# Six weight tiles asked for early, stores moved to SyncE's queue, and one value tile moved behind the triangles, in a hybrid decoder layer

## The chip, the cores and the metric

The kernel runs on the 8 cores of one Trainium2 chip, one launch, without any exchange between the cores. The time is that of the slowest core in microseconds of device time. A profiled execution also gives, for each core, the span from its first to its last instruction and the mean granted clock of TensorE.

Engines are named as in the profile: PE is TensorE (PEld its weight loads), DVE VectorE, ACT ScalarE, POOL GpSimd, SP SyncE. SPq, ACTq and POOLq are the instructions with which these engines issue DMAs. SP's DMAs run on queue 1, ACT's on queue 10, the gathers of POOL on queue 0.

## The reference

One layer of a decoder, for a prompt of 1024 tokens and 8 sample tokens, all in float32:

- `h = rmsnorm(x)`; one projection `h @ w_in` gives queries, keys, values and forget gates of four attention heads, and q, k, v, a gate z and two scalars per head of four DeltaNet heads.
- DeltaNet: a causal convolution of width 4 and SiLU on q, k, v, l2 norm on q and k, then the gated delta rule in chunks of 64 (here 128): for each chunk the triangle `strict(beta * k k^T * decay)` is inverted, and the state S is carried from chunk to chunk. Its outputs are normed and multiplied by `silu(z)`.
- Attention: softmax of `q k^T / sqrt(128) + D[t] - D[s]` under a causal mask, D the running sum of the log forget gates. Each sample token attends to 1024 cached tokens, found through a page table.
- `h = x + mix @ w_o`, then `h + relu(rmsnorm(h) @ w_up)^2 @ w_down`, and a final norm. Keys, values, gates, convolution tail and state are returned too.

## The kernel before

Each core works on its own 128 prompt tokens and one sample token, but computes keys, values and the DeltaNet state for all 1024 prompt positions up to its own (positions not its own are zero). Activations lie transposed, features on the 128 partitions and 1026 tokens along the free side, in three groups of 342 (`G3`).

**The input projection** is 29 blocks of 128 output features, n = 0 to 28, each with a weight tile of 512 KB (`win[n]`, 1024 input features in 8 slices). Block 0 makes the gates, 1 to 4 the DeltaNet keys, 5 to 8 its values, 9 to 12 its queries, 13 to 16 the attention queries, 17 to 20 z, 21 to 28 keys and values of the attention. There are two kinds:

- *Long blocks* (0 to 8 and 21 to 28) cover all tokens. The weight is split into a high part (`hi_a`, made by ACT, `high_part`) and a low part (`lo_a`, by DVE for blocks 1 to 8, by POOL for 21 to 28, `low_part`), x into `act_hi` and `act_lo`, and each of the three groups takes 16 products with the high part (L1580, L1581) and 8 with the low part (L1585). PE waits for the low part before the first L1585 of a block.
- *Short blocks* (9 to 20, `own(n)`) cover only the core's own tokens: 8 products of float32 by 130 or 134 columns (L1572, 16 instructions in the profile), straight from the raw weight and `x_own`, which is the sum of the two parts of x.

**Weight buffers.** `raw_a` is a ring of three tiles. `spare_a` has four tiles in the space of the four split tiles, which the short blocks don't use. `SPARE` says which blocks go there (12 to 15, then 19 and 20), `ROUND` lists the others, and `slot_before(n)` names the block whose tile must be finished before SP may ask for block n.

**Beside the blocks** run small tasks, put between the groups of a block by the table `AUX`: after group g of block n, PE issues the task, and ACT or DVE takes its result from PSUM. For this change these matter:

- `kn` i and `vn` i: PE transposes the keys or values of head i to token rows (8 transposes, L1444), ACT scales or copies them into one of the two halves of `nat` (L836, L843), and a DMA stores the half to `kn_d` or `bv_d` (`send_rows`, L457).
- `tri` i (0 to 7): half of the triangles of one head. PE makes decays and `k k^T` in two banks (L1451, L1452, L1455), ACT takes exponentials (L856), DVE multiplies into one of the two halves of `lt_t` (`decayed`, L1252), a DMA stores it to `lt_d` (`send_triangles`, L463). DVE may write a half only when the store before last has landed (`lt_out`).

Tasks use banks 4 and 5 (`IN_45`) or 6 and 7 (`IN_67`); a task's PE part waits until the one before it in the same banks has been taken.

**Who stores.** Up to block 7 SP stores values, keys and triangles; from block 8 on ACT does, at the end of the next block in its own program. Each engine works through its program in order. SP's program goes over the blocks too: first the weights that may be asked for, then the stores of that block.

**rs_late.** The norm factors `rsb` must be moved before the attention's blocks. POOL copies them to `rs_late` (L673), which lies in the half of `nat` with odd numbers, so POOL waits for the fourth store from that half, which is that of `vn` 3. In POOL's program there follow, in this order, the eight indirect gathers of `clf` (L646, the cached forget gates), and the low parts of blocks 21, 22 and so on (L440).

Behind the projection come the inversion of the triangles, the chain of states with the cached attention beside it (to about 388 us), the output projection and the MLP (from about 398 us on), whose weights SP streams through 33 slots.

Of the kernel before, what the change touches and what calls it, by code (L numbers as in the profile page):

```python
# [12 lines left out]
P = 128  # L13
# [3 lines left out]
KT = D // P  # L17
# [34 lines left out]
GATE, CK0, CV0, CQ0, QA0, Z0, KV0, NBLK = 0, 1, 5, 9, 13, 17, 21, 29  # L52
# [11 lines left out]
for _g in range(1, NG):  # L64
# [6 lines left out]
    (2, 1): ("gates", 0), (3, 0): ("kn", 0), (3, 1): ("prefix", 0), (4, 0): ("kn", 1), (5, 0): ("kn", 2), (6, 0): ("kn", 3),  # L71
    (7, 0): ("rows", 0), (7, 1): ("spread", 0), (7, 2): ("vn", 0),
    (8, 1): ("vn", 1), (8, 2): ("tri", 0), (9, 0): ("vn", 2), (10, 0): ("tri", 1), (12, 0): ("tri", 2), (13, 0): ("tri", 3),
    (14, 0): ("vn", 3), (15, 0): ("tri", 4), (16, 0): ("tri", 5), (17, 0): ("tri", 6), (18, 0): ("tri", 7), (21, 1): ("qsum", 0),
# [10 lines left out]
}  # L85
AUX_AT = {t: i for i, t in enumerate(list(AUX.values()) + list(AUX_G.values()))}

IN_45 = {("tri", i): k for k, i in enumerate((0, 1, 3, 4, 6))}
IN_67 = {t: k for k, t in enumerate(t for t in AUX_AT if t not in IN_45)}
NAT_AT = {t: i for i, t in enumerate(t for t in AUX_AT if t[0] in ("kn", "vn", "av"))}  # L90

# [6 lines left out]
def groups(n):  # L98

    if not own(n):  # L100
        return [(g * G3, G3) for g in range(3)]
    return [(OWN0 - 4, NO + 4)] if n < QA0 else [(OWN0, NO)]
# [14 lines left out]

SPARE = {12: 0, 13: 1, 14: 2, 15: 3, 19: 0, 20: 2}  # L120
ROUND = [n for n in range(NBLK) if n not in SPARE]


def slot_before(n):

    if n in SPARE:
        return max([m for m, s in SPARE.items() if s == SPARE[n] and m < n], default=CQ0 - 1)
    r = ROUND.index(n)
    return ROUND[r - 3] if r >= 3 else -1

# [11 lines left out]
def hymba_share(nc, xT, prm_d, win, wo, wup, wdn, tab_d, cache_k, cache_v, cache_lf, conv_in, ssm_in,  # L142
# [8 lines left out]
    with ctx:  # L151

        def sem(name):
            return ctx.enter_context(nc.semaphore(name))

        def place(name, shape, at, dt=F32):
            return nc.alloc_sbuf_tensor_at(name, shape, dt, offset=SBUF0 + at)
# [49 lines left out]
        at = 7168  # L207
# [48 lines left out]
        RING_B = at  # L256
        x_all = place("x_all", [P, 3, KT, G3], at)
        sqq = place("sqq", [P, H * NO + 8], at + 16448)
        kTh = place("kTh", [P, 2, TOK], at)
        vT = place("vT", [P, TOK], at + 8224)  # L260
        sc = place("sc", [P, SEQ], at + 12352)
# [52 lines left out]
            "sq_ready", "sq_added", "ss_made", "ss_read", "rs_ready", "hi_ready", "lo_ready"))  # L314
        gate_made, gate_copied = sem("gate_made"), sem("gate_copied")
        raw_in, spare_in = [sem(f"raw_in{i}") for i in range(3)], [sem(f"spare_in{i}") for i in range(4)]
        first_split, w_hi_done, w_lo_done, pool_copied = sem("first_split"), sem("w_hi_done"), sem("w_lo_done"), sem("pool_copied")
        group_done, evacuated = sem("group_done"), sem("evacuated")
        dve_step, act_step, pool_step = sem("dve_step"), sem("act_step"), sem("pool_step")
# [91 lines left out]
        def weight(n):  # L411

            hi, lo = hi_a[n % 2][:, :, :], lo_a[n % 2][:, :, :]
            if n in SPARE:
                s = SPARE[n]
                return spare_a[:, s], hi, lo, spare_in[s], 16 * sum(t == s and m <= n for m, t in SPARE.items())
            r = ROUND.index(n)
            return raw_a[:, r % 3], hi, lo, raw_in[r % 3], 16 * (r // 3 + 1)
# [34 lines left out]
        def send_rows(eng, name, i):  # L453

            j, dst = NAT_AT[name, i], kn_d if name == "kn" else bv_d
            eng.wait_ge(aux_taken, taken((name, i)))
            eng.dma_start(dst[:, i].rearrange("c p d -> p c d"), nat[:, j % 2]).then_inc(nat_out[j % 2], 16)  # L457
# [10 lines left out]
        def _(sp):  # L468
            def load_weight(n, src):
                raw, _, _, s, _ = weight(n)  # L470
                m = slot_before(n)
                if n in SPARE or own(m) or 0 <= m < 2:
                    blocks_made(sp, m)
                elif m >= 0:
                    sp.wait_ge(w_lo_done, splits(m) - 1)
                sp.dma_start(raw, src).then_inc(s, 16)
# [8 lines left out]
            sp.dma_start(conv_o[0:2, :], conv_in).then_inc(out_done, 16)  # L485
            asked = 3
            for n in range(NBLK):
                while asked < NBLK and slot_before(asked) <= n:
                    load_weight(asked, win[asked])
                    asked += 1  # L490
                for g in range(len(groups(n))):
                    name, i = AUX.get((n, g), (None, 0))

                    if name in ("kn", "vn") and n < CQ0 - 1:
                        send_rows(sp, name, i)
                    if name == "tri" and n < CQ0 - 1:
                        send_triangles(sp, i)
                if n == 20:

                    for i in range(2):  # L500
                        sp.wait_ge(lt_out[i], 16 * NT // 2)
                    for b in range(NSUB):
                        bs = slice(b * SUB, (b + 1) * SUB)
                        sp.dma_start(Lb[bs], lt_d.rearrange("c h j i -> (c h) j i")[:, bs, bs]).then_inc(tri_in, 16)
                if n == 26:

                    sp.wait_ge(x_made, 1)
                    sp.dma_start(x_d, Xb.rearrange("p i j -> p (i j)")).then_inc(x_out, 16)
                    sp.dma_start(xt_d, Tb.rearrange("p i j -> p (i j)")).then_inc(x_out, 16)
                    sp.wait_ge(x_out, 32)  # L510
                    sp.wait_ge(x_zero, 2)
                    for dst, src in ((X4, x_d), (XT4, xt_d)):
                        for b in range(NSUB):
                            bs = slice(b * SUB, (b + 1) * SUB)
                            sp.dma_start(dst[bs, :, bs], src[bs].rearrange("q (i j) -> i q j", i=SUB)).then_inc(x4_in, 16)
                    for c in range(2):
                        sp.dma_start(triangles(c), lt_d[c].rearrange("h j i -> j h i")).then_inc(lt_first, 16)
# [231 lines left out]
        def _(act):  # L749
# [134 lines left out]
            for n in range(NBLK + 1):  # L884
                if 2 <= n and n + 1 < NBLK and not own(n + 1) and n != KV0 - 1:
                    high_part(n + 1)
                if n == 3:
                    functions(LN_EXP)
                    act.wait_ge(gate_abs, 1)
                    link(act.activation(gab[:, :, :], gab[:, :, :], ACT.Exp, scale=-1.0))  # L890
                    act.activation(gln[:, :, :], gab[:, :, :], ACT.Ln, bias=ones[:, 0:1]).then_inc(gate_log, 1)
                for g in range(len(groups(n)) if n < NBLK else 0):
                    early = g == 0 and AUX.get((n, g), ("", 0))[0] in ("kn", "rows", "tri")
                    if early:
                        aux(*AUX[n, g])
                    for k in range(CONV // P):
                        if g or n != (k + 2 if k < 7 else QA0):
                            continue
                        functions(SILU)
                        if k < 8:  # L900
                            h = k % 4
                            act.wait_ge(conv_done, k + 1)
                            if k >= 6:
                                act.wait_ge(aux_taken, taken(("vn", h - 2)))
                            dst = ckT[:, h, :] if k < 4 else cvT[:, k % 2, :]
                            act.activation(dst, acc[:, k % 2, :], ACT.Silu).then_inc(silu_done, 1)
                        elif k == 8:
                            act.wait_ge(conv_done, 12)
                            act.activation(cq[:, :, :], acc_own[:, :, :], ACT.Silu).then_inc(silu_done, H)
                    if n == 14 and g == 0:  # L910
                        act.wait_ge(silu_done, 12)
                        act.activation(sqq[:, 0:H * NO].rearrange("p (h c) -> p h c", h=H), cq[:, :, :], ACT.Square)
                        act.activation(sqq[:, H * NO:].rearrange("p (h c) -> p h c", h=H), ckT[:, :, SEQ:TOK], ACT.Square)\
                           .then_inc(qk_sq, 1)
                    if n == KV0 - 3:
                        high_part(KV0)
                    if n == KV0 and g == 0:
                        functions(SILU)
                        blocks_freed(act, KV0 - 1)
                        act.activation(zs[:, :, :], zs[:, :, :], ACT.Silu).then_inc(silu_done, 1)  # L920
                    if (n, g) in AUX and not early:
                        aux(*AUX[n, g])

                for g in range(3):
                    name, i = AUX.get((n - 1, g), (None, 0))
                    if name == "vn" and n >= CQ0:
                        send_rows(act, name, i)
                    if name == "tri" and n >= CQ0:
                        send_triangles(act, i)


            def corrected(c, made, ready, parts):
# [960 lines left out]
```

## Time and profile before

| | |
|---|---|
| Three timed runs | 519.55, 521.27, 521.38 us (median 521.27) |
| Profiled execution | 523.18 us, span 521.4 us on core 3, the slowest |
| Spans of the eight cores | 515.9, 510.6, 509.2, 521.4, 514.4, 509.6, 503.2, 509.9 us |
| Busy on core 3 | PE 480.7 us (92%), DVE 203.8, ACT 145.3, POOL 103.4 |
| Chain that ended last | PE 83%, DVE 4%, ACT 4% |
| DMA | 79.65 MB, 153 GB/s in the mean |

The table says that the kernel is nearly all PE, and the spans that the cores differ by 18 us although they do the same work. A row of the timeline gives the start in us, the length in us, the engine and the line of the kernel, the operation with its tiles, and how many instructions were merged; in brackets how long the engine had been idle before and what released it.

### The profile page before, as it was taken

What the parts mean: (1) busy time and instruction counts of PE and PEld (TensorE: products, weight loads), DVE (VectorE), ACT (ScalarE), POOL (GpSimd) and SP (SyncE); (2) the same over time, 40 slices, a digit from 0 to 9 for tenths busy, and PEclk for the clock granted to TensorE, in tenths of its full rate; (3) what the DMA queues carried; (4) which work ended last, traced back from release to release, by engine and by line L of the source; (5) the groups of instructions that cost most, each with busy time, mean ns of one, the idle gap of its engine ahead of it and who ended that gap; (6) DMA issues with size and microseconds to landing.
All of it is one profiled execution on the core that took longest, in us unless ns stands there. A gap on an engine that the chain in (4) does not pass through costs nothing.

```text
span 521.4 us, 8591 instructions; the slowest of 8 cores (503.2 to 521.4 us)
## 1 busy us (share of the span) xinstructions
PE 480.7 (92%) x3612; PEld 465.4 (89%) x3612; DVE 203.8 (39%) x440; ACT 145.3 (28%) x319; POOL 103.4 (20%) x98
## 2 busy tenths in 40 slices
PE   0899999999949699999999999969899999999996
PEld 0679999999949699999899899959899999999996
DVE  1797865664912037566501323723432000000003
ACT  1974643636345421202120242112111100000001
POOL 4001100000003643211115365266900000000000
PEclk9999999999989899999999996988999999999999
DMA  7704133303886341110344881376999999991001
GB/s 208 243 7 157 45 83 79 99 21 82 224 282 181 83 122 40 41 42 0 111 92 115 229 247 41 82 202 200 307 314 338 333 328 323 335 383 47 1 1 42
DMA packets 57192, 79.65 MB, mean 153 GB/s; under 512 B 15922, under 2 KB 41666, under 8 KB 56770
## 3 DMA queue, kind: packets, MB, share of 16 engines
q1 hardware_dynamic: 48274, 71.22, 44.7%
q0 software_dynamic: 1536, 4.21, 3.0%
q10 hardware_dynamic: 7344, 3.67, 2.3%
q8 instruction: 29, 0.48, 0.4%
q14 instruction: 9, 0.07, 0.1%
HBM read 70.13 MB, written 8.97 MB: 152 GB/s over the span
## 4 chain that ended last, share of the span: by engine, by line
PE 83%; DVE 4%; ACT 4%; another core or an unknown queue 3%; issue 2%; DMA 2%; ACTq 1%; SPq 0%; DVEq 0%
PE PS L1741 11%; PE PS L1746 11%; PE PS L1580 11%; PE PS L1581 11%; PE PS L1585 11%; PE PS L1678 3%; PE PS L1663 2%; DMA x_all<-xT 2%; PE PS L1444 2%; PE PS L1639 2%; PE PS L1614 2%; DVE act_lo L1025 2%; PE PS L1648 1%; PE PS L1473 1%
## 5 line engine op out<-in xcount | busy, mean ns | idle before, releaser
L1580 PE MATMUL PS<-act_hi,hi_a 128*128 128x342 f32 x360 | 117.0, 329 | 3.1 <-ACT hi_a L771 3.1
L1581 PE MATMUL PS<-act_lo,hi_a 128*128 128x342 f32 x360 | 114.6, 323 | 0.0
L1580 PEld LDWEIGHTS PS<-act_hi,hi_a 128*128 128x128 f32 x360 | 68.9, 191 | 3.5 <-DVE zs L1079 3.3
L1581 PEld LDWEIGHTS PS<-act_lo,hi_a 128*128 128x128 f32 x360 | 68.8, 191 | 0.1
L1585 PE MATMUL PS<-act_hi,lo_a 128*128 128x342 f32 x360 | 64.2, 320 | 0.0
L1741 PE MATMUL PS<-a_t,raw_c 128*128 128x130 f32 x512 | 59.1, 275 | 0.0
L1746 PE MATMUL PS<-u_t,raw_c 128*128 128x130 f32 x512 | 58.8, 275 | 0.0
L1585 PEld LDWEIGHTS PS<-act_hi,lo_a 128*128 128x128 f32 x360 | 58.3, 189 | 0.0
L1741 PEld LDWEIGHTS PS<-a_t,raw_c 128*128 128x128 f32 x512 | 58.2, 190 | 0.0
L1746 PEld LDWEIGHTS PS<-u_t,raw_c 128*128 128x128 f32 x512 | 58.0, 191 | 0.0
L1388 DVE SCALAR_TENSOR_TENSOR z_t<-PS,rs_t 128x390 f32<-128x390 f32 (+1 forms) x11 | 6.1, 552 | 100.8 <-PE PS L1741 93.8
L1001 ACT ACTIVATE u_t<-z_t 128x390 f32<-128x390 f32 (+1 forms) x11 | 5.7, 519 | 94.6 <-DVE z_t L1388 94.6
L440 POOL TENSOR_TENSOR lo_a<-raw_a,hi_a 128x1024 fp32r<-128x1024 f32 x8 | 19.2, 2406 | 62.6 <-ACT hi_a L771 62.6
L771 ACT ACTIVATE hi_a<-raw_a 128x1024 fp32r<-128x1024 f32 x16 | 16.9, 1056 | 30.3 <-PE PS L1585 28.3
L1533 PE MATMUL PS<-act_hi,hi_a 128*32 128x342 f32 (+1 forms) x48 | 9.8, 347 | 15.2 <-ACT act_hi L776 15.2
L673 POOL COPY rs_late<-rsb 128x1026 f32<-128x1026 f32 x1 | 1.0, 1037 | 110.4 <-DMA bv_d<-nat 110.4
L1075 DVE TENSOR_TENSOR cb<-PS,rsb 128x342 f32<-128x342 f32 (+1 forms) x28 | 12.8, 478 | 25.5 <-PE PS L1585 21.8
L1533 PEld LDWEIGHTS PS<-act_hi,hi_a 128*32 128x32 f32 (+1 forms) x48 | 6.7, 157 | 17.0 <-issue 14.7
L1133 DVE SCALAR_TENSOR_TENSOR acc<-cb,prm,acc 128x1024 f32<-128x1024 f32 x16 | 20.5, 1283 | 0.4
L762 ACT ACT_TABLE_LOAD x13 | 16.7, 1283 | 1.0 <-PEq L1871 0.8
L865 ACT ACTIVATE sc<-PS,arow 128x1024 f32<-128x1024 f32 x4 | 4.5, 1117 | 43.3 <-DVE arow L1189 43.3
L1025 DVE SCALAR_TENSOR_TENSOR act_lo<-x_all,prm,act_hi 128x342 fp32r<-128x342 f32 x24 | 11.9, 569 | 11.4 <-ACT act_hi L776 11.4
(306 smaller groups left out, 754.5 us busy)
## 6 DMA issues: line engine op xcount, KB each, us to landing
raw_c<-wup SPq DMA_DIRECT2D x32, 512.0 KB, 15.1
raw_c<-wdn SPq DMA_DIRECT2D x32, 512.0 KB, 15.2
raw_a<-win SPq DMA_DIRECT2D x23, 512.0 KB
x_all<-xT SPq DMA_DIRECT2D x3, 1368.0 KB, 16.7
wo_t<-wo SPq DMA_DIRECT2D x8, 512.0 KB, 9.8
spare_a<-win SPq DMA_DIRECT2D x6, 512.0 KB, 8.2
kn_d<-nat SPq DMA_DIRECT2D x4, 512.0 KB, 4.5
lt_d<-lt_t ACTq DMA_DIRECT2D x8, 256.0 KB
```

The lines of the kernel that those rows point to most:

```text
L440: eng.tensor_tensor(lo, raw, hi.bitcast(F32), ALU.subtract).then_inc(w_lo_done, 1)
L762: act.preload_act_table_set(name)
L771: act.activation(hi, raw, ACT.Copy).then_inc(w_hi_done, 1)
L1025: ins = dve.scalar_tensor_tensor(act_lo[:, g, k], x_all[:, g, k], col(PR_LN1 + k), act_hi[:, g, k].bitcast(F32), ALU.mult, ALU.subtract)
L1133: link(dve.scalar_tensor_tensor(out[:, 0:w], c[:, f + i:SEQ + i], col(PR_CONV + CW * j + i), out[:, 0:w], ALU.mult, ALU.add))
L1533: pe.matmul(PS[0:m, bank(n, g), 0:G3], w[:, k, 0:m], act_hi[:, g, k], start=(w is hi and k == 0), stop=False)
L1580: pe.matmul(out, hi[:, k, :], act_hi[:, g, k], start=(k == 0), stop=False)
L1581: pe.matmul(out, hi[:, k, :], act_lo[:, g, k], start=False, stop=False)
L1585: last = pe.matmul(out, lo[:, k, :], act_hi[:, g, k], start=False, stop=(k == KT - 1))
L1678: last = pe.matmul(PS[:, 1 + t // 3, NO * (t % 3):NO * (t % 3 + 1)], wo_t[k][:, chunk(t)], mix[:, k, :], start=(t % 3 == 0 and k == 0), st ...
L1741: return pe.matmul(PS[:, g % 3, NO * i:NO * (i + 1)], w[:, chunk(k)], a2_t[:, k, :], start=(i == 0 and k == 0), stop=(k == KT - 1), skip_g ...
L1746: return pe.matmul(PS[:, 4 + t // 3, NO * (t % 3):NO * (t % 3 + 1)], w[:, chunk(t)], u_t[f // TRI % 4][:, f % TRI, :], start=(f == 0 and t ...
```

## The change

- Blocks 9 to 14 get tiles of their own, `ahead_b`, in the space of `x_all` (the layer's input, dead once it has been split and squared). SP asks for all six when it comes to block 3, after waits for the last use of `x_all`; they count on one semaphore.
- `SPARE` is now blocks 15 to 18, one tile each; blocks 19 and 20 join the ring of three.
- All stores of values and triangles are issued by SP, in the block of the task; ACT's loop for them is gone.
- `vn` 3 moves from block 14 to block 19; `tri` 4 to 7 move up by one block, and `IN_45` changes with them so that neighbouring triangles alternate between the bank pairs.
- `sqq` overlaps the tile of block 13, so ACT waits for that block's products before it writes the squares.

```diff
-    (14, 0): ("vn", 3), (15, 0): ("tri", 4), (16, 0): ("tri", 5), (17, 0): ("tri", 6), (18, 0): ("tri", 7), (21, 1): ("qsum", 0),
+    (14, 0): ("tri", 4), (15, 0): ("tri", 5), (16, 0): ("tri", 6), (17, 0): ("tri", 7), (19, 0): ("vn", 3), (21, 1): ("qsum", 0),
...
-IN_45 = {("tri", i): k for k, i in enumerate((0, 1, 3, 4, 6))}
+IN_45 = {("tri", i): k for k, i in enumerate((0, 1, 3, 5, 7))}
...
-SPARE = {12: 0, 13: 1, 14: 2, 15: 3, 19: 0, 20: 2}
-ROUND = [n for n in range(NBLK) if n not in SPARE]
+AHEAD = {9: 0, 10: 1, 11: 2, 12: 3, 13: 4, 14: 5}
+SPARE = {15: 0, 16: 1, 17: 2, 18: 3}
+ROUND = [n for n in range(NBLK) if n not in SPARE and n not in AHEAD]
...
+        ahead_b = place("ahead_b", [P, len(AHEAD), KT, P], at)
...
+            if n in AHEAD:
+                return ahead_b[:, AHEAD[n]], hi, lo, ahead_in, 16 * len(AHEAD)
...
-                while asked < NBLK and slot_before(asked) <= n:
-                    load_weight(asked, win[asked])
+                while asked < NBLK and (asked in AHEAD or slot_before(asked) <= n):
+                    if asked not in AHEAD:
+                        load_weight(asked, win[asked])
                     asked += 1
+                if n == 3:
+
+                    sp.wait_ge(lo_ready, 6)
+                    sp.wait_ge(sq_ready, 3)
+                    for m in AHEAD:
+                        sp.dma_start(ahead_b[:, AHEAD[m]], win[m]).then_inc(ahead_in, 16)
...
-                    if name in ("kn", "vn") and n < CQ0 - 1:
+                    if name in ("kn", "vn"):
                         send_rows(sp, name, i)
-                    if name == "tri" and n < CQ0 - 1:
+                    if name == "tri":
                         send_triangles(sp, i)
...
                         act.wait_ge(silu_done, 12)
+                        blocks_made(act, 13)
...
-                for g in range(3):
-                    name, i = AUX.get((n - 1, g), (None, 0))
-                    if name == "vn" and n >= CQ0:
-                        send_rows(act, name, i)
-                    if name == "tri" and n >= CQ0:
-                        send_triangles(act, i)
```

## Rows read from the trace of the kernel before

**Rows 1.** Table by stretch, core 3: busy us (instructions), granted clock, DMA share, GB/s

```profile
130.00:156.00 26.00, 18.80 (x152) 18.13 (x151) 14.82 (x41) 10.34 (x30) 0.00 (x0) 0.91 0.86 253
156.00:178.00 22.00, 17.96 (x138) 17.07 (x136) 4.28 (x10) 8.77 (x27) 8.81 (x9) 0.95 0.48 133
178.00:297.00 119.00, 117.52 (x742) 112.64 (x742) 53.14 (x123) 24.62 (x30) 36.18 (x23) 0.99 0.33 88
```

**Rows 2.** Timeline of core 3, blocks 11 to 14 and the last value tile

```profile
137.55 6.18 ACTq L457 DMA_DIRECT2D bv_d<-nat  x1
...
145.51 1.95 PE L1572 MATMUL PS<-x_own,spare_a 128*128 128x130 f32 x16
149.77 2.18 ACT L856 ACTIVATE dec<-PS,gK 128x128 f32<-128x128 f32 x8 [11.09 <-issue]
151.24 0.69 DVE L1252 TENSOR_TENSOR lt_t<-PS,dec 128x512 f32<-128x512 f32 x1 [7.50 <-DMA lt_d<-lt_t]
...
154.46 1.94 PE L1444 MATMUL PS<-ident,cvT 128*128 128x128 f32 x8 [7.00 <-ACT cvT L906]
```

**Rows 3.** Timeline of core 3, short blocks with and without a task

```profile
130.97 2.00 PE L1572 MATMUL PS<-x_own,raw_a 128*128 128x134 f32 x16
132.81 1.03 PE L1444 MATMUL PS<-ident,cvT 128*128 128x128 f32 x8
133.99 2.16 ACT L843 ACTIVATE nat<-PS,eN 128x128 f32<-128x128 f32 x8
...
163.46 1.95 PE L1572 MATMUL PS<-x_own,raw_a 128*128 128x130 f32 x16
166.60 1.95 PE L1572 MATMUL PS<-x_own,raw_a 128*128 128x130 f32 x16
```

**Rows 4.** Timeline of core 3, store of the last value tile and POOL

```profile
160.53 0.37 ACTq L457 DMA_DIRECT2D bv_d<-nat  x1
164.10 1.04 POOL L673 COPY rs_late<-rsb 128x1026 f32<-128x1026 f32 x1 [110.45 <-DMA bv_d<-nat]
...
178.50 4.70 POOL L440 TENSOR_TENSOR lo_a<-raw_a,hi_a 128x1024 fp32r<-128x1024 f32 x2 [3.52 <-ACT hi_a L771]
```

**Rows 5.** Line L646, core 3: ns min/median/max, first and last start

```profile
L646 POOL DMA_INDIRECT clf<-cache_lf,idx x8: 940/946/1160, 165.3 to 174.0; - x8
```

**Rows 6.** Timeline of core 3, first products of block 21

```profile
178.56 0.50 PE L1580 MATMUL PS<-act_hi,hi_a 128*128 128x342 f32 x1 [3.14 <-ACT hi_a L771]
...
182.67 1.43 PE L1585 MATMUL PS<-act_hi,lo_a 128*128 128x342 f32 x8
...
186.44 1.42 PE L1585 MATMUL PS<-act_hi,lo_a 128*128 128x342 f32 x8
```

**Rows 7.** Timeline of core 4, the same place

```profile
163.85 1.04 POOL L673 COPY rs_late<-rsb 128x1026 f32<-128x1026 f32 x1 [110.76 <-DMA bv_d<-nat]
...
177.40 2.65 PE L1585 MATMUL PS<-act_hi,lo_a 128*128 128x342 f32 x8 [2.94 <-POOL lo_a L440]
183.98 1.42 PE L1585 MATMUL PS<-act_hi,lo_a 128*128 128x342 f32 x8
```

**Rows 8.** Table by stretch, core 3, blocks 2 to 3

```profile
44.00:62.00 18.00, 18.00 (x123) 17.70 (x122) 15.84 (x30) 10.38 (x26) 3.42 (x2) 1.00 0.23 86
```

**Rows 9.** Table by stretch, core 3, DMA rates and clock in the short blocks

```profile
133.00:140.00 7.00, 6.80 (x58) 6.52 (x57) 6.68 (x18) 3.41 (x13) 0.00 (x0) 1.00 1.00 247
...
145.00:151.30 6.30, 2.46 (x22) 2.27 (x21) 0.06 (x1) 1.53 (x7) 0.00 (x0) 1.00 1.07 369
151.30:156.00 4.70, 1.54 (x8) 1.57 (x9) 1.72 (x4) 4.25 (x8) 0.00 (x0) 0.51 0.63 204
```

**Rows 10.** DMA issues: tiles, engine, count, KB each, median us to landing

```profile
kn_d<-nat SPq DMA_DIRECT2D x4, 512.0 KB, 4.5
```

**Rows 11.** Spans and granted clock by core

```profile
core 0: 515.9 us, clock 0.979
```

**Rows 12.** Timeline of core 0, first low-part products of block 21

```profile
183.58 1.50 PE L1585 MATMUL PS<-act_hi,lo_a 128*128 128x342 f32 x8
```

More of the change, by code:

```diff
@@ L316, in hymba_share @@
         raw_in, spare_in = [sem(f"raw_in{i}") for i in range(3)], [sem(f"spare_in{i}") for i in range(4)]
+        ahead_in = sem("ahead_in")
         first_split, w_hi_done, w_lo_done, pool_copied = sem("first_split"), sem("w_hi_done"), sem("w_lo_done"), sem("pool_copied")
```

## The prediction

> **What bounds the kernel now.** I read the page first: PE is busy for 92% of the span, and the chain that ended last is 83% PE, so a change pays only where PE stands still. The table by stretch then shows where that is: in the twelve short blocks (130 to 178) PE is busy for 18.80 of 26 and 17.96 of 22 us, in the long blocks behind them for 117.52 of 119 [rows 1]. So some 11 us of PE's idle time lie in the stage that is changed, and what is lost or won at its end goes through to the end of the kernel, since the long blocks have no room to give it back.
>
> The timeline of that stage shows the stall. ScalarE issues a store of values that keeps it for 6.18 us and a store of a triangle right behind, and so its exponentials of tri 2 and tri 3 start only at 149.77, idle for 11.09 before. VectorE stood waiting in the same stretch for the landing of the first triangle store, until 151.24. PE ran block 14 at 145.51 and then waited 7.00 us, until 154.46, to transpose the last value tile (vn 3), whose input ScalarE had not made [rows 2]. From there a short block with a triangle task takes 163.46 to 166.60, 3.14 us, without gaps [rows 3].
>
> The second thing to see is GpSimd. It copies rs_late when the store of vn 3 has landed (164.10), then issues eight gathers of clf (first at 165.3, last at 174.0 [rows 5]), and only then makes the low parts of blocks 21 and 22 (178.50, 4.70 us for both) [rows 4]. On core 3 the low part waits for ScalarE's high part, not for the gathers, and PE reaches the low-part products of block 21 at 182.67 [rows 6]. On core 4 PE came sooner and there the row names the other bound: rs_late at 163.85, and PE's L1585 idle for 2.94 us for POOL's low part until 177.40 [rows 7]. From rs_late's start to that product it is 177.40 - 163.85 = 13.55 us; by core 3's pieces 1.2 from the copy's start to the first gather, 8.7 to the last, 0.9 for that, 2.35 for one low part and 0.2 between them make 13.4 [rows 4, 5]. I take 13.5. This is a fixed string of GpSimd work behind one store, and the change moves that store.
>
> **The change, part by part.**
>
> *Weights of blocks 9 to 14 in the fourth block.* Six DMAs of 512 KB, 3.1 MB, which SP issues in one go behind block 6's load. The new waits on lo_ready and sq_ready are met by then: x is read for the last time before block 1 ends. In the stretch from 44 to 62 the DMAs move 86 GB/s at a share of 0.23, while PE is busy throughout [rows 8]. At 247 to 369 GB/s [rows 9] the 3.1 MB take 8.5 to 12.7 us, less than that stretch. What is next on SP's queue is the first kn store and the weight of block 7, which is needed three blocks on. Cost 0; if that cover failed it would be the excess over the three blocks' slack, so I keep 0 to 1 us.
>
> *SP's queue at the end of block 8.* Before, SP asked for four weights there (129.8), three more as blocks 9 to 11 ended and two more behind 12 and 14. Now seven are asked for in one burst (15 to 21, 3.67 MB), and behind them, on the same queue, come the stores of vn 1, tri 0, vn 2, tri 1. What matters is when tri 0 has landed, for VectorE takes tri 2 only then, and PE's tri 4 now needs tri 2 taken. Up to tri 0 it is 3.67 + 0.52 + 0.26 = 4.46 MB. Counted from 133, all of it at 247 GB/s ends at 151.1, all of it at 369 at 145.1 [rows 9]; at 247 up to 140 and at 369 from there, as it went before, at 147.4. VectorE's product (0.7 us) makes that 148.1, and PE would start tri 4 one short block (1.84 us) behind 145.51, at 147.3 [rows 2, 3]. So the stall is 0 to 4.5 us, and I take **0.8**, the mixed rates, since this is the row of the same stretch. The Trainium skill (DMA: Bandwidth & Descriptors, Queues, rings and completion order) says each DMA engine shares itself between the queue rows that have work, packet by packet. This speaks against the change: a store on ScalarE's row takes its turns beside the loads, one on SP's row stands behind all of them. By turns the 0.79 MB of two stores, at half of 247 GB/s from 134, would land near 140, and the sum would be 0.8 less.
>
> *Stores from SP instead of ScalarE.* ScalarE loses eleven sends (eight triangles, three of values), and with them the 11.09 us without an operation [rows 2], which lay on the path to vn 3's transposes. The same skill page (Issuing engines are not separate DMA queues) calls the sequencer time saved by several issuing engines small; rows 2 show it large here. SP has nothing else due at that time but these loads and stores, so its own issuing costs 0.
>
> *vn 3 behind the triangles.* PE's 7.00 us wait goes. From block 14's start, four steps of 3.14 bring block 18 to 158.07; block 18 has no task now and takes 1.84 (as 130.97 to 132.81 [rows 3]), so block 19 starts at 159.9 and the transposes of vn 3 at 161.7. From the transposes' start to the last of ScalarE's scalings it was 132.81 to 133.99 + 2.16 = 136.15, 3.34 us [rows 3]. So vn 3 is taken at 165.05, with the 0.8 at 165.85.
>
> *What is late next.* The store of vn 3 before was issued at 160.53, with rs_late at 164.10: 3.57 us [rows 4]. Now it is issued at about 165.95, behind the weight of block 22 on the same queue. The stores from SP landed in 4.5 us at the median [rows 10]; I take 4.2 (3.6 to 5.5). rs_late starts at 170.15, and PE can do block 21's low-part products at 170.15 + 13.5 = 183.7. PE itself is at that point at 161.7 + 0.9 (the transposes) + 1.84 (block 20) + 2.5 (the high-part products, see below) = 167, so it stands for some 16 us. Before, the same point was 182.67. So the 7 us taken out of the triangles come back as a longer wait: **+1.0**, between -0.7 (no stall at tri 4, 3.57 for the store, 13.4) and +5.
>
> *The clock.* Before, the high-part products of block 21 ran behind a wait of some 3 us, from 178.56 to 182.67, 4.1 us for 16 matmuls, where 24 took 3.77 right behind them (182.67 to 186.44), so 16 take 2.5 [rows 6]. That cost 1.6 and is already inside 182.67. Now these products run early and cost nothing, but the 16 us wait comes behind them, and the slow stretch falls on products that are on the path. Core 4 shows this order: from 177.40 to the next group's L1585 at 183.98 it took 6.58 us instead of 3.77, 2.81 more [rows 6, 7]. After the 7 us wait the eight transposes took 1.94 instead of 1.03 [rows 2, 3], 0.9 more in them alone, in a stretch with a granted clock of 0.51, the lower of the two levels [rows 9]. I take **+2.0**, between 1.6 and 2.8.
>
> *The small ones.* ScalarE's wait for block 13 before its squares stands behind tri 4, which PE issues after block 14: met, 0. IN_45's new order only shifts which banks are used: 0. The stores and loads of blocks 22 and 23 are asked for at 160 to 166 and needed after 183: 0.
>
> Sum on core 3, the slowest: 521.4 + 1.0 + 2.0 = 524.4 us of span. The profiled execution took 523.18 us, 1.8 more than its span, and the timed runs had a median of 521.27, so I carry the difference over: 521.27 + 3.0 = **524.3 us**. The other cores gain nothing either, since the same string binds them: core 4 has 514.4 - 177.4 = 337.0 behind its L1585, with its 2.8 of clock inside, and would end at 520.7; core 0 has 515.9 - 183.6 = 332.3 [rows 11, 12] and would end at 518.0 with the 2.0. Core 3's tail, 521.4 - 182.7 = 338.7, is the longest.
>
> **The rivals.**
>
> 1. *The time PE wins reaches the end.* If GpSimd's string did not bind, block 21's low-part products would start when PE comes, at about 167 instead of 182.67: -15.6 us, 505.7. It decides at one point: whether rs_late starts before 153.5; and a gain at all needs it before 167.2, with the clock's 2.0 counted. For it speaks that PE's 7 us wait is real [rows 2]; against it that the copy waits for this very store, in order, with the gathers behind it [rows 4], and that core 4 already waits on it [rows 7]. 4 in 100.
> 2. *Core 3's long tail was chance.* Behind its L1585 it has 338.7 us where core 0 has 332.3 [rows 6, 11, 12], for the same work. With a tail of 332.3 everywhere: 183.7 + 2.0 + 332.3 = 518.0 of span, 3.4 less, 517.9. Against it: the three timed runs lie within 2 us of each other and of this span. 10 in 100.
> 3. *The burst holds the stores longer.* tri 0 lands at 152 and not at 146 to 149, VectorE and with it tri 4 stand 5 us, and all of it goes into vn 3's store: +8, 529. For it: VectorE waited until 151.24 in that traffic before [rows 2], and the low rate gives 151.1. Against it: 1 MB less is asked for by then. 12 in 100.
> 4. *The low ends hold.* No stall at tri 4, 3.6 for the store, 1.6 of clock: -0.6 + 1.6 = +1.0; or the single costs near them: 522.3 (521 to 523.8), no change that can be told. 30 in 100.
> 5. *It does not do what it says*: something waits in the first 130 us for the early loads, +1 to +3: 4 in 100, counted as slower.
>
> **How the numbers follow.** My forecast has 40 in 100, of which 33 are above 523.9 and 7 below. About 0.5%, 2.6 us, is what a measurement of this kernel can tell. Slower: 33 + 12 + 4 = 0.49. Within: 30 + 7 = 0.37. Faster: 4 + 10 = 0.14. The forecast's own range is 522.5 to 527. The range for all reaches down to rival 2 and up to rival 3, 518 to 529, leaving out rival 1 and the ends of 2 and 3.
>
> **What would show it.** In the changed kernel: no DMA issue of ScalarE in 130 to 178 and its exponentials right behind each triangle; PE without a gap from 130 to some 162 and vn 3's transposes at 160 to 164; rs_late at 169 to 171; POOL's low part of block 21 right behind the eighth gather with no idle time of ScalarE between; a wait of PE at L1585 for POOL of 12 to 17 us, ending at 182 to 186 on all eight cores, whose spans then lie closer together; a granted clock below 1 just behind it. VectorE's wait for lt_d before tri 2 shows the burst: it should end at 146 to 149. The prediction is wrong if PE does not wait there, or if the slowest core gets to that product much earlier or later than 184 us.

## The result, and the profile after

The changed kernel takes **527.65 us** (median of five runs, 526.29 to 531.93) against 521.27: 1.016 times the time before, 95% interval 1.010 to 1.023. By the medians that is 6.4 us slower; by the means, from which the ratio is taken, 528.65 against 520.14, it is 8.5 us (four executions of the kernel before, five of the changed one). In some executions the cores of one die or of both have a lower granted clock and take some per cent longer, and these are left out of every time and ratio from here on. The forecast was 3.0 us slower, 524.3. The range held the time; the size was missed by more than half.

The stage went as worked out. The timeline of the changed kernel on core 3 (start us, length us, engine and line, operation, count, idle time before and what ended it); L1258 is the triangle's product, L1450 the transposes of vn 3, L462 its store:

```profile
148.06 0.69 DVE L1258 TENSOR_TENSOR lt_t<-PS,dec 128x512 f32<-128x512 f32 x1 [4.70 <-DMA lt_d<-lt_t]
148.81 0.50 PE L1457 MATMUL PS<-T1r,sel 128*128 128x512 f32 x1 [1.73 <-DVE lt_t L1258]
...
163.27 1.04 PE L1450 MATMUL PS<-ident,cvT 128*128 128x128 f32 x8
...
166.63 0.36 SPq L462 DMA_DIRECT2D bv_d<-nat  x1
...
170.32 1.04 POOL L685 COPY rs_late<-rsb 128x1026 f32<-128x1026 f32 x1 [117.06 <-DMA bv_d<-nat]
171.53 1.16 POOL L658 DMA_INDIRECT clf<-cache_lf,idx  x1 [0.17 <-issue]
...
180.24 0.95 POOL L658 DMA_INDIRECT clf<-cache_lf,idx  x1 [0.27 <-issue]
181.22 4.66 POOL L445 TENSOR_TENSOR lo_a<-raw_a,hi_a 128x1024 fp32r<-128x1024 f32 x2
183.61 2.65 PE L1591 MATMUL PS<-act_hi,lo_a 128*128 128x342 f32 x8 [15.01 <-POOL lo_a L445]
```

PE's wait of 7.00 us for ScalarE [rows 2] is gone. In its place PE stands 15.01 us for GpSimd's low part, behind the same string of copy, eight gathers and low part as before [rows 4, 5], and that string starts at 170.32 instead of 164.10. PE comes to the low-part products of block 21 at 183.61, where it came at 182.67 [rows 6].

The table by stretch of core 3 has the same columns as [rows 1]:

```profile
130.00:156.00 26.00, 24.06 (x199) 23.15 (x198) 16.28 (x44) 13.88 (x39) 0.00 (x0) 1.00 0.75 233
156.00:178.00 22.00, 12.61 (x105) 12.22 (x103) 2.41 (x6) 9.76 (x22) 6.16 (x7) 0.89 0.59 132
178.00:297.00 119.00, 112.89 (x708) 108.08 (x708) 51.82 (x119) 18.82 (x24) 37.62 (x24) 0.96 0.27 74
```

PE is busier by 5.3 us in the first stretch and less busy by 5.4 and 4.6 us in the two behind it: won, and given back with interest.

What the sum did not have is on the other seven cores. Spans by core of the changed kernel:

```profile
core 0: 521.3 us, clock 0.967
core 1: 519.3 us, clock 0.979
core 2: 520.0 us, clock 0.970
core 3: 519.6 us, clock 0.979
core 4: 525.9 us, clock 0.960
core 5: 517.0 us, clock 0.976
core 6: 521.3 us, clock 0.967
core 7: 517.4 us, clock 0.976
```

Core 3, on which the sum was made, ends 1.8 us *earlier* than before. All others end later, core 6 by 18. The timeline of every core has three points that can be found in both kernels; here are the stretches between them, means over the eight cores, in us:

| | before | after |
|---|---|---|
| first low-part product of block 21 | 177.4 (170.1 to 183.6) | 183.0 (180.8 to 184.7) |
| from there to the first product of the inversion | 111.9 | 113.2 |
| through inversion and chain of states to the first MLP product | 99.5 (97.0 to 104.7) | 100.9 (96.5 to 104.5) |
| MLP to the end | 123.0 | 123.1 |

Before, some cores came to block 21 thirteen us sooner than others; after, all are late alike. The first two rows are the change. The rise in the third is within what the kernel before does by itself: in two more profiles of it, which come below, that stretch had a mean of 100.5 and 101.3.

### The profile page after: what moved, and what is told of

Same layout as the page of the kernel before. It is cut to its first block, busy times and chain, and to the rows that moved or that the text cites. A ratio compares the mean times of both kernels' runs of the same rounds, so it can differ in the third digit from the quotient of the medians.

```text
span 525.9 us, 8593 instructions; the slowest of 8 cores (517.0 to 525.9 us)
## 1 busy us (share of the span) xinstructions
PE 482.7 (92%) x3612; PEld 467.7 (89%) x3612; DVE 205.9 (39%) x440; ACT 145.2 (28%) x319; POOL 103.2 (20%) x98
## 4 chain that ended last, share of the span: by engine, by line
PE 55%; POOL 6%; DVE 2%; issue 2%; DMA 1%; ACT 0%; DVEq 0%; POOLq 0%
PE PS L1747 11%; PE PS L1752 11%; PE PS L1591 6%; PE PS L1587 5%; PE PS L1586 5%; PE PS L1684 3%; PE PS L1479 1%; PE PS L1471 1%; POOL pages L756 1%; POOL pages L726 1%; DMA pages<-cache_v,idx 1%; POOL pages L658 1%; PE PS L1654 1%; DVE pp L1155 1%; PE PS L1620 1%
## 5 line engine op out<-in xcount | busy, mean ns | idle before, releaser
L1591 PE MATMUL PS<-act_hi,lo_a 128*128 128x342 f32 x360 | 65.5, 324 | 17.1 <-POOL lo_a L445 17.1
L1539 PEld LDWEIGHTS PS<-act_hi,hi_a 128*32 128x32 f32 (+1 forms) x48 | 7.4, 173 | 15.6 <-issue 13.2
```

The costliest lines, as they stand in the source:

```text
L1539: pe.matmul(PS[0:m, bank(n, g), 0:G3], w[:, k, 0:m], act_hi[:, g, k], start=(w is hi and k == 0), stop=False)
L1591: last = pe.matmul(out, lo[:, k, :], act_hi[:, g, k], start=False, stop=(k == KT - 1))
```

## The experiments

Ratios are to the kernel before on the same chip, with a 95% interval; the time beside it is the median. On two of the three other chips the MLP took 3 to 6 us longer in the mean of the cores than the 123 us here, for every kernel profiled there, so times in us are not compared across chips: the kernel before had a median of 522.4 beside the runs marked A, 521.8 beside B, 520.8 beside C. "Block 21" is short for PE's first low-part product of that block.

### Was core 3's place at the end a matter of chance?

**Kernel before, unchanged, two more profiles.**

> The kernel before, unedited, one more profile. Theory: its eight cores come to block 21's low-part products anywhere between 170 and 184, mean about 177.5, against 182.5 in the changed kernel; from the first product of the inversion to the MLP 96 to 105 us, mean 100, as in all kernels of this study. Rival (those tails are shorter in the kernel before): mean under 99.

> The same again: which core is the slowest changes from execution to execution, and so does the core whose clock falls between 300 and 350. If the slowest of the first profile (core 3) is slowest here too, its long tail belongs to the core and not to chance.

They took 519.16 and 520.80 us; the slowest core was core 6 (517.4) in the first and core 2 (519.1) in the second. Core 3 had spans of 510.4 and 515.8. So it is not core 3 that is slow. But the cores are not spread at random either. DMA issues of ScalarE and the transposes of vn 3 on cores 2 and 3 of the second profile:

```profile
137.03 5.40 ACTq L457 DMA_DIRECT2D bv_d<-nat  x1
142.47 5.91 ACTq L463 DMA_DIRECT2D lt_d<-lt_t  x1
150.81 0.37 ACTq L463 DMA_DIRECT2D lt_d<-lt_t  x1
153.17 1.09 PE L1444 MATMUL PS<-ident,cvT 128*128 128x128 f32 x4 [6.23 <-ACT cvT L906]
...
135.79 2.71 ACTq L457 DMA_DIRECT2D bv_d<-nat  x1
138.54 4.04 ACTq L463 DMA_DIRECT2D lt_d<-lt_t  x1
146.75 0.37 ACTq L463 DMA_DIRECT2D lt_d<-lt_t  x1
147.60 1.07 PE L1444 MATMUL PS<-ident,cvT 128*128 128x128 f32 x8 [1.91 <-ACT cvT L906]
```

Core 2 has the long stall, core 3 hardly any. I took the same row on each core of the three profiles of before: 13 of the 24 have a wait of 5.2 to 7.2 us, 11 have 1.9, and none lies between. With the long wait rs_late starts at 162.4 to 165.0 and block 21 comes at 179.4 in the mean, with the short one at 155.5 to 157.8 and 172.5. In 11 of the 12 pairs of neighbours (0 and 1, 2 and 3, and so on) exactly one core has the long wait. The table by stretch shows the two sharing something; 141 to 145 us, core 2 and core 3 of that profile:

```profile
141.00:145.00 4.00, 4.00 (x36) 3.92 (x35) 2.06 (x9) 0.00 (x0) 0.00 (x0) 1.00 1.00 294
141.00:145.00 4.00, 4.00 (x36) 3.92 (x36) 0.92 (x3) 2.20 (x8) 0.00 (x0) 1.00 1.02 337
```

In that stretch all four pairs of this profile are split so, 259 to 294 GB/s on the core with the long wait and 336 to 355 on its neighbour. The Trainium skill (HBM Reference, Specifications (TRN2)) says that the two cores of a pair share the bandwidth of one HBM domain; the rows fit that, though the sum of a pair here, 595 to 631 GB/s, lies below the 716 it states. What decides which of the two gets less is not shown. What follows: the forecast took a stall that half of the cores have for the state of all of them. The slowest of eight was a core with the long stall in all three profiles.

**Kernel after, unchanged, on another chip.**

> The changed kernel again, unedited, beside the kernel before with many runs of both. Theory (all eight cores are level at block 21, 181 to 185, so the mean span rises by 5.5 + 2 us against the kernel before, and the slowest of eight is the one whose granted clock falls in the chain of states): mean span 7 to 8 us up, slowest core 5 to 8 us up, ratio 1.010 to 1.017. Rival (only the slowest core's own shift of 3 us counts, as predicted): ratio 1.004 to 1.007. Taking POOL's gathers away gave a kernel at 1.000 of before; this one should be about 10 us above that.

531.48 us (B), ratio 1.018 (1.010 to 1.025). PE waits 15.0 to 15.4 us for the low part on every core, and block 21 comes at 179.9 to 186.1, mean 182.5. The result repeats. The mean of the eight spans rose by 11.0 us there, more than the 7 to 8 expected.

### Is it GpSimd's string?

**The changed kernel with the eight gathers of clf asked for in block 8.**

```diff
-                if n == 19:
+                if n == 8:
```

> The changed kernel with one edit: the eight gathers of clf stand in POOL's program at block 8, where POOL is idle, instead of block 19. Theory (POOL's string behind the store of vn 3 sets block 21): the string is 9.7 us shorter, low part of block 21 right behind rs_late (170.3 + 1.0 + 0.1 + 2.4), PE goes on at 174 on all cores instead of 181 to 185, its wait is 5 us instead of 15 to 17, time about 518. Rival (the burst of weights on SP's queue or the early loads cost the time): within 2 us of the changed kernel, 526 to 529.

521.74 us (A), ratio 1.000 (0.997 to 1.003). The time in us is that of a chip with the longer MLP; what counts is the ratio. Core 3:

```profile
169.69 1.04 POOL L685 COPY rs_late<-rsb 128x1026 f32<-128x1026 f32 x1 [106.92 <-DMA bv_d<-nat]
170.70 4.65 POOL L445 TENSOR_TENSOR lo_a<-raw_a,hi_a 128x1024 fp32r<-128x1024 f32 x2
173.09 2.65 PE L1591 MATMUL PS<-act_hi,lo_a 128*128 128x342 f32 x8 [6.22 <-POOL lo_a L445]
```

The copy starts where it did, and from there PE needs 3.4 us instead of 13.3. The ratio falls by 0.016 to 0.018, some 9 us. The gathers in that string are the loss. The other cores wait 5.4 to 6.2 us and come at 170.9 to 178.5.

**The same, and the copy of rs_late behind the low part of block 21.** The later memset of the space that rs_late shares waits for the copy.

```diff
+                if n == KV0:
+                    pool.wait_ge(rs_ready, 1)
+                    pool.wait_ge(nat_out[1], 16 * H)
+                    pool.tensor_copy(rs_late[:, :], rsb[:, :]).then_inc(pool_copied, 1)
...
-                if n == 18:
-                    pool.wait_ge(rs_ready, 1)
-                    pool.wait_ge(nat_out[1], 16 * H)
-                    pool.tensor_copy(rs_late[:, :], rsb[:, :]).then_inc(pool_copied, 1)
```

> As the kernel with the gathers at block 8, and rs_late is copied behind the low part of block 21, so nothing of POOL's stands between the store of vn 3 and that low part. Theory: PE does not wait at block 21, reaches its low-part products at about 168.6 on all cores without a fall of the clock, time 509 to 512: the 7 us taken out of the triangles then do reach the end. The tails behind that point stay at 333 to 341 us, the longest of eight setting the time. Rival (tails got longer because of the change itself, not because all cores are level): the tails are all at 338 or more. Rival (burst): still 525 or more.

513.16 us (A), ratio **0.983** (0.979 to 0.987). Core 3:

```profile
161.26 2.35 POOL L445 TENSOR_TENSOR lo_a<-raw_a,hi_a 128x1024 fp32r<-128x1024 f32 x1 [97.76 <-ACT hi_a L784]
...
167.63 1.42 PE L1592 MATMUL PS<-act_hi,lo_a 128*128 128x342 f32 x8
...
169.52 1.04 POOL L677 COPY rs_late<-rsb 128x1026 f32<-128x1026 f32 x1 [5.90 <-DMA bv_d<-nat]
```

PE does not wait at block 21, comes at 167.63, and its eight products take 1.42 us, not 2.65: the granted clock is 1.00 on all cores from 168 to 190. This is rival 1 of the prediction, with the condition it named (GpSimd's string does not bind) made true: core 3 comes when it said, at about 167, but the kernel gains some 9 us and not 15.6. The other cores come at 165.7 to 176.2; what makes three of them late stands below, with the gathers.

**The changed kernel with vn 3 back in block 14** (with the triangles and `IN_45` of before).

> The changed kernel with vn 3 back at block 14 and tri 4 to 7 back one block; early weights and stores from SP stay. Theory: vn 3 is taken at about 152, its store has landed at 157, the gathers end at 168, low part of block 21 at 171, PE waits 2 to 4 us there instead of 15 to 17; time 513 to 517, faster than the kernel before too. Rival (the burst of weights or SP's queue is what costs): 525 or more. Rival (moving the stores made no difference): 520 to 522, like before.

517.12 us (A), ratio 0.991 (0.988 to 0.994). The store of vn 3 is issued at 151.52 on core 3, rs_late starts at 154.3 to 156.3 on all cores, the gathers end by 167.3, and PE waits at most 0.6 us for the low part of block 21. Cores 0 to 3 come to that product at 167.8 to 169.4, cores 4 to 7 at 174.2 to 176.3. So the early weights and the stores on SP's queue are worth 0.9% to the kernel; moving vn 3 turns that into a loss of 1.6%.

**vn 3 in block 14, gathers early and copy behind the low part.**

> The kernel with POOL free, and vn 3 back at block 14 with tri 4 to 7 one block later. Theory (with POOL out of the way the place of vn 3 matters little, since early weights and stores from SP took ScalarE's 11 us away): within 2 us of the one with vn 3 behind the triangles, 0.981 to 0.987 of before. Rival (vn 3 behind the triangles is what saves PE's wait): 4 to 7 us slower than it.

511.37 us (C), ratio 0.984 (0.980 to 0.988), within the intervals the same as the 0.983 with vn 3 in block 19. PE stands 1.9 to 2.4 us for vn 3 there. Where vn 3 stands matters by what queues behind its store, and by little else.

**The kernel before with the gathers in block 8.**

> The kernel before with the gathers of clf at block 8 alone. Theory: cores that waited for POOL at block 21 (2.94 us and less) no longer do, and the waits of 4 to 7 us that cores 0 to 3 had beside the gathers (168 to 178) go with them if the gathers cause them; block 21's low-part products at about 176 where they were at 183; 514 to 519. If those waits have another cause, 519 to 521, no change.

519.41 us (A), ratio 0.996 (0.993 to 0.999), a gain of 2 us where 514 to 519 was expected: half of the cores still have the long stall. And the gathers bring a cost with them that the expectation did not have: they hold back other engines. ScalarE on core 3 of the kernel before, whose last gather starts at 174.0 [rows 5]:

```profile
174.96 1.15 ACT L856 ACTIVATE dec<-PS,gK 128x128 f32<-128x128 f32 x4 [7.01 <-remote]
```

Such idle times, of up to 7 us and put down to "remote" or "issue", stand beside the gathers on ScalarE and VectorE of cores 0 to 3 in all three profiles of the kernel before, and not on cores 4 to 7. They explain why [rows 6] showed core 3 waiting for ScalarE and not for GpSimd: the gathers reached it another way. On chip A it is cores 4 to 7: with vn 3 back in block 14 ScalarE stands idle there for 4.8 to 8.65 us beside the gathers, and these cores came to block 21 late.

With the gathers in block 8 they run from 52 to 63, no such idle time stands beside their old place, and it stands beside the new one. ScalarE's same operation on core 7, in the kernel before and in this one, and PE's wait on core 7 of this one:

```profile
59.09 0.28 ACT L830 ACTIVATE sqk<-PS 128x128 f32<-128x128 f32 x1 [1.53 <-PE PS L1444]
```

```profile
66.24 0.28 ACT L830 ACTIVATE sqk<-PS 128x128 f32<-128x128 f32 x1 [10.05 <-remote]
```

```profile
PE PS L1423 <- ACT nat L836: 7.9, 1, 7.9
```

All seven profiles with the gathers in block 8 have such a wait of PE for ScalarE between 50 and 100 us, of 1.7 to 7.9 us on one to three cores; the other seven profiles have none. Core 5 of the kernel with POOL free waited 5.5 us and was its last at block 21, at 176.2. So the gathers are not free in block 8 either, and no run here has them in a place where they cost nothing.

### The queue the stores take, and the size of the burst

**The changed kernel with the stores from block 8 on ScalarE**, as before.

> The changed kernel, but stores of values and triangles from block 8 on are issued by ScalarE as before; early weights, the burst and the late vn 3 stay. If ScalarE's issuing is what held the kernel before: two issues of 4 to 6 us again, exponentials of tri 2 late, PE waits 3 us or more at tri 4, vn 3 and with it POOL's string 2 to 4 us later, 1.02 of before. If a queue of their own lets the stores pass the burst: tri 0 lands near 140, no wait at tri 4, block 21 1.5 us earlier than in the changed kernel.

533.84 us (B), ratio 1.022 (1.013 to 1.030). DMA issues of ScalarE on core 3, and rs_late:

```profile
137.11 5.83 ACTq L462 DMA_DIRECT2D bv_d<-nat  x1
142.98 2.93 ACTq L468 DMA_DIRECT2D lt_d<-lt_t  x1
...
166.36 0.38 ACTq L462 DMA_DIRECT2D bv_d<-nat  x1
173.31 1.04 POOL L685 COPY rs_late<-rsb 128x1026 f32<-128x1026 f32 x1 [120.10 <-DMA bv_d<-nat]
```

Two things. The first triangle's store frees VectorE at 147.76 on core 3, against 148.06 from SP (all cores 144.3 to 148.8, against 144.5 to 148.4), so a queue of its own brought this store nothing, where the prediction's sum by turns had 140. And vn 3's store takes 6.95 us from its issue to rs_late, against 3.69 from SP (all cores 6.1 to 7.5, against 3.7 to 4.0 for the changed kernel on the same chip), where it stands ahead of a weight and four loads on one queue. Here SP issued its weights at 163.2 and the four loads at 166.3, beside the store and not behind it. PE stands 17.6 to 18.8 us for the low part. ScalarE's long issues are there too, 5.83 and 2.93 us, but PE's wait at tri 4 was 0 to 2.1 us and not the 3 or more expected of them. The Trainium skill (DMA: Bandwidth & Descriptors, Issuing engines are not separate DMA queues) calls the sequencer's time for an issue usually small beside the DMA itself; here one took longer than the 5.0 us in which a weight tile landed at the median.

**Gathers early, copy behind the low part, and weights 17 to 21 asked for one block later.**

```diff
-                while asked < NBLK and (asked in AHEAD or slot_before(asked) <= n):
+                while asked < NBLK and (asked in AHEAD or slot_before(asked) <= n) and not (n == 8 and asked >= 17):
```

> The kernel with POOL free (gathers at block 8, rs_late behind the low part of block 21), and SP asks only for the weights of blocks 15 and 16 at the end of block 8; 17 to 21 are asked for one block later, behind the stores of vn 1 and tri 0. Theory (the burst in front of the stores costs PE 1.4 to 1.7 us at tri 4): tri 0 lands at 138 to 140 instead of 147, PE has no wait at tri 4, block 21 is reached 1.5 us earlier, 511 to 512 where that kernel had 513.2, ratio to before 0.979 to 0.981. Rival (the late loads are now late for block 17 or 21): a wait for weights there and no gain.

A miss. 514.36 us (B), ratio 0.988 (0.977 to 0.998), no gain on 0.983 that this interval could show. Waits of PE on core 3, 129 to 166 us (line, what it waited for, total, times, longest):

```profile
PE PS L1458 <- DVE lt_t L1259: 3.4, 2, 3.2
```

The stores of vn 1 and tri 0 now left first (130.08 and 135.26), but the five weights went in between tri 0 and tri 1, and it was tri 1's landing that VectorE then waited for, 8.43 us, until 152.48. The wait only moved to the next triangle.

**The same start, weights 19 to 21 asked for at block 11.**

```diff
-                while asked < NBLK and (asked in AHEAD or slot_before(asked) <= n):
+                while asked < NBLK and (asked in AHEAD or slot_before(asked) <= n) and not (n < 11 and asked >= 19):
```

> The kernel with POOL free, and SP asks for the weights of blocks 19 to 21 only at block 11 (15 to 18 still at the end of block 8), so 2.1 MB instead of 3.7 stand in front of the stores of vn 1 and tri 0. Theory: tri 0 lands at 143 to 145, tri 1 at 146 to 148, no wait of PE at tri 4 or tri 5, 0 to 1.5 us earlier at block 21, 0.980 to 0.984 of before. If the burst moves the wait to tri 5, as asking for 17 and 18 late did: 0.985 or more.

507.30 us (C), ratio **0.975** (0.970 to 0.979): faster than both kernels. The same view of core 3, and two spans:

```profile
PE PS L1458 <- DVE lt_t L1259: 0.2, 1, 0.2
```

```profile
core 3: 504.1 us, clock 0.988
...
core 7: 496.9 us, clock 0.992
```

With four weights and not seven ahead of the first stores, PE waits 0.2 to 0.5 us in all from 129 to 172 on each of the eight cores, block 21 comes at 165.5 to 170.4 on all eight, and the spans lie within 7.2 us of each other. The last of them, core 3, is the one that had waited 4.0 us for ScalarE behind the early gathers.

### The tails

**Gathers early, copy behind the low part, and five filler products in PE's 1.1 us gap ahead of one stage of the chain of states.**

> The kernel with POOL free and five products of float32 128 by 128 into a free bank in the 1.1 us in which PE waits for ScalarE ahead of the last attention product, at the start of the chain of states; they change nothing of the result. Theory A (this gap is what lets the granted clock fall on some cores 10 us later): fewer cores under 1.00 between 300 and 330, mean clock up by 0.003 or more, slowest core 2 to 4 us earlier, 509 to 511. Theory B (the fall has another cause): as without them, 513 to 514.

515.80 us (B), ratio 0.987 (0.980 to 0.993), no gain on 0.983. With the gap filled the granted clock still falls on two cores while PE is busy throughout, here on core 3:

```profile
295.00:300.00 5.00, 5.00 (x37) 5.00 (x36) 1.42 (x6) 1.70 (x4) 5.00 (x5) 0.76 0.13 36
```

On core 7 it is 0.82 in the same stretch. So the fall does not need the gap, and the experiment doesn't say what it needs. On cores 4 to 7 the clock falls again between 320 and 340, to 0.66 to 0.79 in a stretch of 10 us, but there PE had just stood idle for 3.5 to 5.1 us.

## Why the prediction was off by half, step by step

- *Early weights of blocks 9 to 14, cost 0.* Right: issued between 47 and 52 on core 3, landed by 63, and PE had no wait for them.
- *The burst, stall of 0.8 us at tri 4.* The mechanism was right, VectorE at 148.06 to the tenth, but PE waited 1.73 on core 3, 0.9 more than forecast. On the eight cores it was 0 to 2.3, in the mean 1.1.
- *Stores from SP, vn 3 at 161.7 and its store at 165.95.* Transposes at 163.27, store at 166.63, each 0.7 later than the sum with its 0.8 has it, which is the rest of the stall. The landing on core 3 was quicker than taken, 3.7 us against 4.2, and so rs_late came at 170.32 against 170.15. On cores 4 and 5 the store took 5.5 and 5.4.
- *GpSimd's string of 13.5 us.* 183.61 less 170.32 is 13.3. PE's wait was 15.0 where 16 was said, since PE was at the wait at 168.6.
- *The clock, +2.0.* Right. From block 21 to the inversion it took 112.6 to 113.7 us, where cores with no wait for the low part have 111.1 (cores 0 to 3 of the kernel before among them): 1.5 to 2.6. The granted clock was 0.50 to 0.75 from 180 to 190, behind the wait, on all cores.
- *Where it failed: the last step*, "Sum on core 3, the slowest: 521.4 + 1.0 + 2.0 = 524.4 us of span" and "I carry the difference over: 521.27 + 3.0", with core 3's tail as "the longest" and core 4 put at 520.7. It takes two things for fixed that are drawn anew in each execution, the long stall and the long tail. The profiled execution of before, 523.18 us, was 1.9 above the median: a core with the long stall had the long tail as well. I took its 521.4 as the base and then took the 1.9 off again. After the change no draw at the stall is left, as every core is late, so any of eight tails may be the long one; core 4 had it, with 341.2 us behind its first low-part product where 337.0 was forecast. Core 3's own tail was 336.0, not 340.7. In numbers: 3.0 forecast, + 1.9 for the base, + 1.5 for core 4 over core 3 as forecast (525.9 against 524.4 of span: 1.1 at block 21, 0.4 behind it), 6.4 measured. These terms are those of two single executions. What repeats is the mean over the cores: PE came to block 21 at 183.0 and 182.5 in the two profiles of the changed kernel, and at 177.4, 175.8 and 175.4 in the three of the kernel before. Core 3, which had the long stall and the gathers' hold in the first of these, was 0.9 later.

What makes a tail long shows in the table by stretch of cores 4 and 5 of the changed kernel, 316 to 336 us:

```profile
316.00:326.00 10.00, 10.00 (x65) 10.00 (x65) 3.08 (x7) 2.35 (x8) 6.44 (x6) 0.70 0.16 62
326.00:336.00 10.00, 10.00 (x71) 9.47 (x69) 4.33 (x10) 0.70 (x3) 2.04 (x2) 0.62 0.18 54
...
316.00:326.00 10.00, 10.00 (x96) 9.81 (x96) 6.98 (x12) 2.75 (x9) 7.50 (x7) 1.00 0.19 52
326.00:336.00 10.00, 10.00 (x97) 9.81 (x96) 8.04 (x14) 1.95 (x4) 2.08 (x2) 1.00 0.36 107
```

PE is busy throughout on both, but core 4 issues 136 matmuls in 20 us at granted clocks of 0.70 and 0.62, core 5 does 193 at 1.00. Core 3 had the same in the kernel before, 0.83 and 0.66 from 306 to 326. Why the clock falls on one core and not on another with the same work stays open.

Of the rivals, the second (core 3's long tail was chance) was right in its premise and wrong in its price: the long tail did not go away, it went to another core. The first came true in the experiments once the string was cut, for 9 us, and 13 with the smaller burst, instead of its 15.6. The fourth, low ends hold, did not: the landing was at the low end (3.7), the stall and the clock were not. The third, the burst holding the stores longer, did not happen in the changed kernel; where weights 17 to 21 stood between two triangles it did, until 152.48 and with a stall of 3.2. The fifth, a wait in the first 130 us for the early loads, did not happen on any core.

## What to carry to other kernels

Before a wait is moved, list what is queued behind the operation that ends it on every engine; here one store held a copy, eight gathers and two low parts, and moving it later cost more than the stall it removed. When such work is moved itself, look at its new neighbours too: the gathers delayed ScalarE in either place. Where the time is that of the slowest of several cores, read each row of the argument on all of them: a stall that half of the cores have is no state of the kernel, and a change that makes all cores late alike costs more than the shift of the slowest. Forecast from the median execution's slowest core, and leave the long tail to whichever core draws it.

## What the runs showed of the hardware that I had not expected

- A stall has two sizes, 1.9 or 5.2 to 7.2 us, and in 11 of 12 pairs exactly one core has the long one: two neighbours loading at once got 259 to 294 and 336 to 355 GB/s.
- Beside eight indirect gathers of GpSimd, ScalarE and VectorE stand idle for up to 10 us, on cores 0 to 3 in the profiles of the kernel before and of chip C, on cores 4 to 7 in those of chips A and B. Where the gathers were moved, the idle times moved with them. The mechanism is open.
- A store alone on ScalarE's queue landed in 6.1 to 7.5 us beside SP's loads; in line ahead of them on SP's queue it took 3.7 to 4.0 on the same chip.
